# Norm sums by VectorE, and half of a branch product placed ahead of the matrix memory, in a three-block kernel

**Profile.** The page is one execution under the profiler, slowest core; times in us unless marked ns, Lnnn a source line. Parts: engine busy times, 40 slices in busy tenths (PEclk is TensorE's granted clock), DMA queues, the critical chain, the costliest instruction groups (busy, mean ns, idle before and its releaser), DMA issues.

```text
span 1679.5 us, 28110 instructions
## 1 busy us (share of the span) xinstructions
PE 1610.8 (96%) x11658; PEld 1512.8 (90%) x11658; DVE 1265.3 (75%) x1557; ACT 944.6 (56%) x1011; POOL 47.8 (3%) x43
## 2 busy tenths in 40 slices
PE   6999999999998998999999999999999899999997
PEld 6989999999998988999999998898899688888886
DVE  5998685776666798685777665785895789888986
ACT  4747654554545746664554444455543677777674
POOL 0100001000000110001000000000000000000000
PEclk9999999999998999999999998899999899999999
DMA  7555445455565465445555554254344499999993
GB/s 219 160 170 169 144 133 184 151 194 181 175 199 140 140 176 163 142 141 170 176 188 178 186 175 150 76 173 129 103 160 150 158 345 362 364 356 353 355 358 118
DMA packets 223408, 325.92 MB, mean 194 GB/s; under 512 B 21584, under 2 KB 180176, under 8 KB 223312
## 3 DMA queue, kind: packets, MB, share of 16 engines
q1 hardware_dynamic: 223312, 324.55, 58.6%
HBM read 320.20 MB, written 1.05 MB: 191 GB/s over the span
## 4 chain that ended last, share of the span: by engine, by line
PE 80%; DVE 12%; ACT 4%; issue 3%; DMA 0%; POOL 0%; DVEq 0%; ACTq 0%
PE bank L2133 24%; PE bank L2135 23%; PE bank L2134 23%; DVE w_lo L1263 3%; PE bank L2201 1%; ACT w_hi L748 1%; PE bank L2485 1%; DVE w_lo L1719 1%; DVE work L1750 1%; PE bank L2591 1%; DVE work L1257 1%; DVE work L1393 1%; PE bank L2644 0%; DVE work L1449 0%; ACT work L847 0%
## 5 line engine op out<-in xcount | busy, mean ns | idle before, releaser
L1263 DVE TENSOR_TENSOR w_lo<-w_raw,w_hi 128x2048 fp32r<-128x2048 f32 x158 | 362.6, 2295 | 116.3 <-ACT w_hi L748 115.5
L2133 PE MATMUL bank<-act_h,w_hi 128*128 128x256 f32 (+1 forms) x1408 | 406.7, 289 | 18.3 <-DVE act_l L1299 8.6
L2135 PE MATMUL bank<-act_h,w_lo 128*128 128x256 f32 (+1 forms) x1408 | 399.0, 283 | 0.0
L2134 PE MATMUL bank<-act_l,w_hi 128*128 128x256 f32 (+1 forms) x1408 | 398.9, 283 | 0.0
L748 ACT CAST w_hi<-w_raw 128x2048 fp32r<-128x2048 f32 x158 | 300.3, 1902 | 34.2 <-PE bank L2135 34.2
L2133 PEld LDWEIGHTS bank<-act_h,w_hi 128*128 128x128 f32 x1408 | 268.1, 190 | 24.2 <-issue 11.9
L2134 PEld LDWEIGHTS bank<-act_l,w_hi 128*128 128x128 f32 x1408 | 268.5, 191 | 0.4
L2135 PEld LDWEIGHTS bank<-act_h,w_lo 128*128 128x128 f32 x1408 | 268.1, 190 | 0.0
L2135 PE MATMUL bank<-u_h,w_lo 128*128 128x256 f32 x768 | 217.1, 283 | 0.0
L2133 PE MATMUL bank<-u_h,w_hi 128*128 128x256 f32 x768 | 216.7, 282 | 0.0
L2134 PE MATMUL bank<-u_l,w_hi 128*128 128x256 f32 x768 | 216.3, 282 | 0.0
(11 more groups left out here) (471 smaller groups left out, 2872.6 us busy)
## 6 DMA issues: line engine op xcount, KB each, us to landing
w_raw<-in_w_in SPq DMA_DIRECT2D x88, 1024.0 KB, 5.6
w_raw<-in_ffn_up SPq DMA_DIRECT2D x48, 1024.0 KB, 5.1
w_raw<-in_e_gate SPq DMA_DIRECT2D x25, 1024.0 KB, 6.7
w_raw<-in_ffn_down SPq DMA_DIRECT2D x24, 1024.0 KB, 5.0
w_raw<-in_e_up SPq DMA_DIRECT2D x22, 1024.0 KB, 6.8
w_raw<-in_e_down SPq DMA_DIRECT2D x22, 1024.0 KB, 6.9
w_raw<-in_w_out SPq DMA_DIRECT2D x16, 1024.0 KB, 5.2
w_raw<-in_w_branch SPq DMA_DIRECT2D x12, 1024.0 KB, 5.1
```

The lines of the kernel that those rows point to most:

```text
L1263: V.tensor_tensor(w_lo[c % RING][:], w_raw[c % RING][:], w_hi[c % RING][:].bitcast(F32), ALU.subtract).then_inc(sem[f"lo_ready{c % RING}"], 1)
L2133: mm(out, a_hi, b_hi, start=first, stop=False, skip_group_check=True)
L2134: mm(out, a_hi, b_lo, start=False, stop=False, skip_group_check=True)
L2135: return mm(out, a_lo, b_hi, start=False, stop=last, skip_group_check=True)
```

**Starting point.**

- median of three runs: 1681.19 us (1678.88 to 1681.67)
- the profiled execution, its own time: 1681.25 us
- span of its instructions: 1679.5 us
- mean granted TensorE clock: 0.979 of full
- TensorE busy: 1610.8 us, 96%
- VectorE busy: 1265.3 us, 75%
- ScalarE busy: 944.6 us, 56%
- GpSimd busy: 47.8 us, 3%

**Computes.**

```python
for l in range(2):                                   # the first block's two layers
    h = rms_norm(x, norm_mix[l])                     # the opening norm of a layer
    (m_qk, m_v, m_o, m_i, m_f, r_x, r_g, a_q, a_k, a_v, a_qi, a_ki, a_w, gates) = split(h @ w_in[l])
    y_a = mlstm(...m_qk, m_v, m_i, m_f) * sigmoid(m_o)   # matrix memory, four heads
    y_b = gelu(r_g) * rg_lru(conv(r_x))                  # linear recurrence
    y_c = dsa_attention(a_q, a_k, a_v, a_qi, a_ki, a_w)  # attention over 64 selected keys
    g_a, g_b, g_c = split(sigmoid(gates))
    merged = g_a * (y_a @ w_branch[l,0]) + g_b * (y_b @ w_branch[l,1]) + g_c * (y_c @ w_branch[l,2])
    x = x + merged @ w_out[l]
    x = x + ffn(rms_norm(x, norm_ffn[l]))
x = rms_norm(x, norm_final)                          # the norm between the blocks
u = rms_norm(concat(meta_tokens, x), norm_mix_2)     # the second block's opening norm, 272 tokens
...                                                  # state-space branch, short convolution, experts
```

**Modification.** Two edits. In the first, the squares of a layer's opening norm, of the norm between the blocks and of the second block's opening norm are added by VectorE (three additions of two tiles each, then one of the two halves, `add_squares`), and `token_sums` then makes one matmul for each span of tokens on what is left. In the second, the table `SECTION` is rebuilt: the first half of the recurrence's branch (gates (1,0), (1,1) and `wb` (1,0)) becomes chunks 12 to 14, mv and mo become 15 to 18, mqk 19 to 22, and the parts of the matrix memory start at step `MEMORY` = 23 in place of 20, with the silu at 22 in place of 19. The four gates of the matrix memory's branch now stand together (32 to 35) ahead of its two `wb` chunks (36, 37), and the last two of them are kept in a tile of their own, `gate_last`. The steps of the attention are not renumbered.

```diff
-SECTION = [("rx", 0), ("rx", 1), ("rg", 0), ("rg", 1), ("qi", 0), ("qi", 1), ("q", 0), ("q", 1),
-           ("k", 0), ("k", 1), ("v", 0), ("v", 1), ("mv", 0), ("mv", 1), ("mo", 0), ("mo", 1),
...
+SECTION = ([("rx", 0), ("rx", 1), ("rg", 0), ("rg", 1), ("qi", 0), ("qi", 1), ("q", 0), ("q", 1),
+            ("k", 0), ("k", 1), ("v", 0), ("v", 1)]
+           + half_branch(1, 0)
+           + [("mv", 0), ("mv", 1), ("mo", 0), ("mo", 1), ("mqk", 0), ("mqk", 1), ("mqk", 2), ("mqk", 3)]
...
+MEMORY = 23
...
-    return [(part, (c - 20 - part) // 2) for part in sorted(parts, reverse=True)
-            if 0 <= c - 20 - part < 2 * HEADS_M and (c - 20 - part) % 2 == 0]
+    return [(part, (c - MEMORY - part) // 2) for part in sorted(parts, reverse=True)
+            if 0 <= c - MEMORY - part < 2 * HEADS_M and (c - MEMORY - part) % 2 == 0]
...
-                    ins = A(gate[:, b:b + 2, :], ps, ACT.Tanh, scale=0.5)
+                    dst = gate_last if i in ((0, 2), (0, 3)) else gate
+                    ins = A(dst[:, b:b + 2, :], ps, ACT.Tanh, scale=0.5)
...
-                if c == 19:
+                if c == MEMORY - 1:
                     for i in range(4):
                         silu(L, i)
...
+            def add_squares(L, n, sq):
+                for i in (1, 2, 3):
+                    add_square(L, n, sq, i)
+                add_halves(sq)
...
             def norm(L):
+                add_squares(L, 0, norm_f)
                 need(dve, "std_ready", L, 1)
...
+                if columns is not None:
+                    add_squares(DEPTH, n, norm_f2[:, :, 0:width])
                 need(dve, "std_ready", DEPTH, n + 1)
...
             def token_sums(bank, squares, spans, L, n):
 
-                for i in range(4):
-                    need(pe, "squares", L, 4 * n + i + 1)
-                    for k in (2 * i, 2 * i + 1):
-                        for s, (t, width) in enumerate(spans):
-                            ins = mm(bank[0:width, s:s + 1], squares[:, k, t:t + width], ones[:, 0:1],
-                                     start=k == 0 and s == 0, stop=k == KT - 1, skip_group_check=True)
+                need(pe, "squares_added", L, n + 1)
+                for s, (t, width) in enumerate(spans):
+                    ins = mm(bank[0:width, s:s + 1], squares[:, 0, t:t + width], ones[:, 0:1],
+                             start=True, stop=True, skip_group_check=True)
                 ins.then_inc(sem["sum_done"], 1)
```

More of the change, by code:

```diff
@@ L57, with half_branch @@
 RING = 3
-SECTION = [("rx", 0), ("rx", 1), ("rg", 0), ("rg", 1), ("qi", 0), ("qi", 1), ("q", 0), ("q", 1),
-           ("k", 0), ("k", 1), ("v", 0), ("v", 1), ("mv", 0), ("mv", 1), ("mo", 0), ("mo", 1),
-           ("mqk", 0), ("mqk", 1), ("mqk", 2), ("mqk", 3)]
 BRANCHES = (1, 2, 0)
[L65 to L68, removed]
+def half_branch(branch, half):
+    return [("gate", (branch, 2 * half)), ("gate", (branch, 2 * half + 1)), ("wb", (branch, half))]
+SECTION = ([("rx", 0), ("rx", 1), ("rg", 0), ("rg", 1), ("qi", 0), ("qi", 1), ("q", 0), ("q", 1),
+            ("k", 0), ("k", 1), ("v", 0), ("v", 1)]
+           + half_branch(1, 0)
+           + [("mv", 0), ("mv", 1), ("mo", 0), ("mo", 1), ("mqk", 0), ("mqk", 1), ("mqk", 2), ("mqk", 3)]
+           + half_branch(1, 1) + half_branch(2, 0) + half_branch(2, 1)
+           + [("gate", (0, _i)) for _i in range(4)] + [("wb", (0, _i)) for _i in range(2)]
+           + [("wo", _i) for _i in range(4)])
+MEMORY = 23
 MIX = len(SECTION)
@@ L193 @@
     par_w=64, small_landed=64, small_hi=1, small_lo=1, small_done=1,
-    squares=8, squares_added=1, sum_done=2, inverse_ready=1, inverse_spread=1, std_ready=2, scaled=8, act_hi=4, act_lo=4, x_ready=8,
+    squares=8, squares_added=2, sum_done=2, inverse_ready=1, inverse_spread=1, std_ready=2, scaled=8, act_hi=4, act_lo=4, x_ready=8,
     u_hi=4, u_lo=4, ff_scaled=N_FF, ff_up=N_FF,
@@ L335, in program @@
         em_b, den_b, h_m, c_m, s_m, std_m = (at(68 + i, T) for i in range(6))
-        gate = at(74, NB, T)
+        gate, gate_last = at(74, NB, T), at(25, NB, T)
         small_raw = at(74, KT, P)
@@ L824, in evacuate @@
                     b = 2 * (i[1] % 2)
-                    ins = A(gate[:, b:b + 2, :], ps, ACT.Tanh, scale=0.5)
+                    dst = gate_last if i in ((0, 2), (0, 3)) else gate
+                    ins = A(dst[:, b:b + 2, :], ps, ACT.Tanh, scale=0.5)
                 ins.then_inc(sem["evac_act"], 1)
             def silu(L, i):
-                need(act, "evac_dve", L, 2 + i + 1)
+                need(act, "evac_dve", L, evacuations(SECTION.index(("mqk", i)) + 1, True))
                 A(mqk[:, 2 * i:2 * i + 2, :], mqk[:, 2 * i:2 * i + 2, :], ACT.Silu).then_inc(sem["silu_done"], 1)
@@ L1364, in evacuate @@
                             need(dve, "wb_sum", L, n - 1)
-                        STT(dst, gate[:, 2 * half:2 * half + 2, :], 1.0, ps, ALU.add, ALU.mult)\
+                        factor = gate_last if i == (0, 1) else gate
+                        STT(dst, factor[:, 2 * half:2 * half + 2, :], 1.0, ps, ALU.add, ALU.mult)\
                             .then_inc(sem["evac_dve"], 1)
@@ L2217, in norm @@
             def norm(L):
[L2219 removed]
+                need(pe, "squares_added", L, 2)
                 mm(psum[7][:, 0:T], ones[:, 0:P], u_sq[:, 0, :], start=True, stop=True).then_inc(sem["sum_done"], 1)
```

**After the run.** The kernel now needs 0.91% more time.

The changed kernel takes 1696.28 us (median of 4 runs, 1695.68 to 1696.9), the kernel before 1680.75 us: ratio 1.0091, 95% interval [1.0079, 1.0104]. It is slower by 15.3 us by the ratio and by 15.5 us by the medians. The forecast was +16.5 us, 1697.8 us.

A forecast was written before the change was run, and what follows sets the result against it. TensorE, busy for 96% of the span, was taken as the bound. Waits 14.6, clock +8.4, layer ends -0.8 and norms -5.7 gave +16.5 us on 1681.25: 1697.8 us; own range 1690 to 1704, full range 1682 to 1705.

The forecast's parts named there:

- The norms: Adding squares on VectorE at four norms: -2.7 in layer 0, +0.8, +0.8, -4.6 at the second block's opening; sum -5.7 us.
- The two norms forecast as 0.8 us dearer: Layer 1's entry and the norm between the blocks: VectorE's additions make each later by about 0.8 us.
- the 1.5 that I held for the clock's rise: Behind the entries, products meet TensorE's rise from half clock differently: 1.5 us either way in all.
- The first place: Steps 12 to 17: VectorE takes out the moved `wb` late, chunk 15 waits 4.3 us; turning 2.3 and 2.5 us later.
- the old waits: TensorE's waits for the scaled probabilities before the turning, 2.23 us in layer 0 and 5.06 in layer 1, would go.
- in layer 1 chunk 14 should have waited 3.3 us for `y_l`: Layer 1, chunk 14: a 3.3 us wait for `y_l`, ready at 635.2, before another 4.3 us for the bank.
- The second place: Steps 21 to 23: ScalarE has 16.2 us of work against TensorE's 11.3, a new wait of 4.9 us in each layer.
- The lower price of a table load: ScalarE's next instruction starts 1.29 us after a table load; the skill's 2.66 us would make the sum 5.5 us higher.
- The clock: Two new half-clock falls in each layer at 2.7 us, less one of today's at 2.4: +8.4 us.
- The fall that goes in layer 1: Today's half-clock stretch behind the 5.06 us wait in layer 1 disappears, worth 2.4 us.
- The rival without falls: Same new waits but the clock stays up: +5.7 us, 1687.0 us; chance 0.20.
- The rival on the other side: Branch is good cover, both old waits and today's fall go: -16.2, 1665.1 us; chance 0.12 with partial-wait versions.

The follow-up runs named there:

- e1: Kernel before with VectorE's additions of squares at the norms alone, the order of the chunks as before: 1675.02 us, 0.9963.
- e3: Changed kernel with the four silus behind the scaling of the attention's second tile in ScalarE's order: 1691.55 us, 1.006.
- e4: Changed kernel with the first mv chunk ahead of the moved `wb`, which becomes chunk 15: 1688.31 us, 1.004.
- e6: Changed kernel reordered: gates 12 and 13, mo 14, `wb` 15, mo 16, mqk 17 to 20, mv 21 and 22, silus at step 20: 1670.76 us, 0.9943.
- e5: Changed kernel with mqk at chunks 15, 16, 19, 20, mv at 21, 22 and the silus at step 20: 1683.51 us, 1.0015.
- e8: Changed kernel with ten useless matmuls of ones at step 23 and nine ahead of the bank wait at chunk 15: 1687.35 us, 1.0038.
- e10: Kernel before with VectorE's additions only at layer 0's entry and the second block's opening norm: 1673.19 us, 0.9951.
- e11: Kernel of e6 with VectorE's additions only at layer 0's entry and the second block's opening norm: 1669.79 us, 0.9931.
- e7: Changed kernel with ten useless matmuls of ones on TensorE at step 23, ahead of the wait for the scaling: 1690.74 us, 1.0061.
- e9: Kernel of e6 with TensorE's waits at the layer entries and the second block's norms filled with matmuls of ones: 1668.24 us, 0.9925.
- e12: Kernel of e11 with TensorE's waits at the entries filled with matmuls of ones, fewer places than e9: 1666.94 us, 0.9915.

**Why the prediction was right, and where it wasn't.**

**The norms, -5.7.** Right in mechanism and size: measured -2.65 + 0.40 + 0.51 - 4.67 = -6.4 us. In e1 the same four pieces give -5.7; its -6.2 as a whole holds other shifts too, layer 0's middle above all. The two norms forecast as 0.8 us dearer came at 0.79 and 0.90 in e1 and at 0.40 and 0.51 in the changed kernel, where the clock fell later: behind layer 0 at 539.3, 10.4 us into the piece, in e1 at 527.7, 9.2 us into it; between the blocks at 1061.6 and 1039.7, 10.5 and 9.2 us into it. The stretch behind the second block's opening gave another 1.7 us, a little beyond the 1.5 that I held for the clock's rise; in the other kernels with the same norms the stretch from the first product to the router's first wait is 0.0 (e3), 0.3 (e1), 0.5 (e4, e6) and 1.7 us (e5) shorter than the 248.08 of before, so that it varies more than the change explains.

**The first place, waits of 4.3 us.** Right: 3.97 and 4.04 us, chunk 15 released by L1380, the old waits gone, the turning with 0.36 us at most. (By the prediction's own times, 135.7 - 131.2, layer 0 had 4.5; it also waited 0.68 us ahead of chunk 14, for which the prediction had nothing.) e4 moved the `wb` by one chunk and the wait went; e8 filled the wait and its fall of the clock went. One more detail failed without consequence: in layer 1 chunk 14 should have waited 3.3 us for `y_l`, and waited 0.54. TensorE came some 3 us later, because the clock fell at 621.2 (6.8 us) behind a wait of 2.13 us at the index scores, where the kernel before had 1.94 us and no fall. Chunk 15's start depends on VectorE alone, so nothing changed behind it.

**The second place, waits of 4.9 us.** Right: 4.65 in both layers. ScalarE's row of work was forecast as 16.2 us and took 15.87. The lower price of a table load, 1.29 us, is what the trace shows again (183.58 to 184.88, 190.80 to 192.09). By the Trainium skill ("ScalarE: Activation LUTs", What ACT_TABLE_LOAD costs), 2.66 us with its drain, the wait would have been 7.4 us, an estimate; no row here shows such a drain.

**The clock, 4 x 2.7 - 2.4.** The count was right, the single prices were not. The falls at the first place were 3.4 us long and cost about 1.8 us, those at the second 10.2 us long and cost 3.6 to 3.9. Together 1.8 + 3.6 = 5.4 a layer, which is 2 x 2.7 by luck. The fall that goes in layer 1 was worth what was said: from the turning to where ScalarE takes out chunk 18 it takes 680.80 - 674.01 = 6.8 us now (9.15 before, 6.79 in layer 0 before). What the prediction passed over is that the trace of before has a fall behind a short wait too: it took 2.23 us in layer 0 as a length that brings none, but 2.13 us at the index scores of the same layer were followed by 6.8 us at half clock. The forecast doesn't use it, since the new waits are 4 us and more.

```profile
101.15 3.12 PE L2288 MATMUL bank<-work 64*128 64x128 f32 x16 [2.13 <-ACT work_b L954]
101.70:108.50 6.80, 6.80 (x34) 6.58 (x33) 6.62 (x8) 4.66 (x6) 0.00 (x0) 0.50 0.78 236
```

**The sum.** +16.5 forecast, +14.6 between the profiled executions. The two middles came out 0.35 us above their forecast together, so the 2 us lie at the norms and in the stretch behind the last of them (-1.75 us, for which the sum had nothing). The rival without falls (1687.0) is what e8 made, 1687.35; that it agrees so closely is in part chance, with the other fall in e8's layer 0. The rival on the other side, the branch as good cover (1665.1), was refused for the reason that the prediction gave, VectorE's lag at step 14. With this lag met the order gains, but less than that rival had: 3.4 us by e10 and e11, against its 9.7 us for the two old waits and the fall.

What stays open is what decides whether 2.1 to 2.5 us of idling are followed by a fall. Layer 0's turning had none behind 2.23 us before, layer 1's in e10 none behind 2.44, chunk 15 in e7 none behind 2.50; layer 0 in e6 had one behind 2.39, in e5 one behind 2.46, the index scores before one behind 2.13, and e5 even one behind 0.75. This makes 2 us in either direction that I couldn't forecast and can't explain.

**What to carry to other kernels.**

A block of work that is moved into a gap as cover needs all its engines free there: ask who takes its result out, and when that engine comes to it. Compare the queue of the engine that is waited for, from one release to the next, with what the waiting engine has to do meanwhile; here this sum was right to 0.4 us at both places and at e3's turnings and e5's; it missed by 0.4 and 0.8 us in e4 and by 1.4 us in e6's layer 0. And treat 4 us of an idle TensorE as costing the wait and a fall of the clock behind it, here 1.5 to 3.9 us: a few useless matmuls in a known wait tell the two apart, and can stay where they gain.

**What the runs showed of the hardware.**

- The half-speed stretch behind waits of the same length has different lengths: behind 2.13 us at layer 0's index scores 6.8 us in the changed kernel and 3.4 in e8, behind 4.05 us at layer 1's chunk 15 6.8 us in e5 and 3.4 in e7. An edit that only shifts what follows by 2.7 us (e1) cost 2.1 us in a stretch that it doesn't touch.
- A matmul of ones by ones in f32, 128x256, takes two records and 0.45 us at full clock (4.48 us for ten), against 0.118 us for one of the products. In e7 and e8 the clock stayed at 1.00 through them and behind them, where it had been 0.50, and so it did in e9 at layer 1 and in the second block. It is no sure means: in e12 it was at half for part of the fills of both layers (14.4 to 17.8, 522.9 to 529.8).
- On ScalarE a table load that stands ahead of a wait is taken during the wait: in the kernel before it starts at 173.92, lasts 1.28 us, and the instruction behind it starts only at 179.64, after 4.43 us of waiting for VectorE.
